# At most four row gathers open in a one-core expert-retrieval layer

### What is the reference?

```
h = x + W_out [ RMSNorm(attention(q, k, v)), conv(c) ]      # [q|k|v|c] = RMSNorm(x) W_in
xn = RMSNorm(h)
experts, gates = top 16 of (k1 scores + k2 scores), per head  # 8 x 16 = 128 per token
act = gelu(sum_d u_tab[experts] * xn)                         # 128 dot products per token
y   = h + sum_k (gates * act)_k * v_tab[experts]_k            # 128 weighted rows per token
```

### Which lines change?

Pool gets one more wait ahead of each gather. The gathers of u and v are numbered in the order in which Pool issues them (`place`, with `at_place` as its inverse), and before gather number p Pool waits until gather number p - 4 has landed. The rings, the order of the gathers, the waits on used rows and all other engines stay as they were.

```diff
+FLYING = 4
...
+            def place(kind, n):
+
+                if kind == "u":
+                    return n + max(0, n - LAG)
+                return n + min(n + LAG + 1, CHUNKS * ROWS)
+
+            def at_place(p):
+
+                alternate = 2 * CHUNKS * ROWS - LAG
+                if p < LAG:
+                    return "u", p
+                if p >= alternate:
+                    return "v", p - CHUNKS * ROWS
+                n, kind = divmod(p + LAG, 2)
+                return ("v", n - LAG) if kind else ("u", n)
+
             def gather(kind, c, e):
 
                 n = row_of(c, e)
                 before = n - RING[kind]
+                here = place(kind, n)
+                assert at_place(here) == (kind, n)
+                if here >= FLYING:
+                    hold(pool, *landed(*at_place(here - FLYING)), pool_passed)
                 if before >= 0 and kind == "u":
                     hold(pool, dotted, before + 1, pool_passed)
                 elif before >= 0 and in_side(before // ROWS, before % ROWS):
```

### What did one profiled run look like?

The page is one execution under the profiler, slowest core; times in us unless marked ns, Lnnn a source line. Parts: engine busy times, 40 slices in busy tenths (PEclk is TensorE's granted clock), DMA queues, the critical chain, the costliest instruction groups (busy, mean ns, idle before and its releaser), DMA issues.

```text
span 3098.2 us, 30074 instructions
## 1 busy us (share of the span) xinstructions
PE 2677.4 (86%) x7609; PEld 1207.1 (39%) x7609; DVE 2153.0 (69%) x5205; ACT 866.3 (28%) x2032; POOL 2007.7 (65%) x2062
## 2 busy tenths in 40 slices
PE   8999679878897889879997999789987999777777
PEld 4455334423352334324452445334442445222223
DVE  1161895788659875889569975989578975954443
ACT  2233132113321342125311442136312542111111
POOL 1000177677777777677777777677767777777775
PEclk9999889999999999999999999999999999999999
DMA  6112499999999999999999999999999999999999
GB/s 240 30 32 72 157 385 398 398 385 410 408 409 380 400 408 409 384 399 410 407 406 377 410 408 409 387 396 400 410 392 394 396 385 409 385 402 410 409 409 365
DMA packets 320463, 1121.47 MB, mean 362 GB/s; under 512 B 36465, under 2 KB 44681, under 8 KB 320296
## 3 DMA queue, kind: packets, MB, share of 16 engines
q0 software_dynamic: 294912, 1073.87, 88.1%
q1 hardware_dynamic: 25384, 45.72, 4.2%
HBM read 1111.01 MB, written 8.45 MB: 361 GB/s over the span
## 4 chain that ended last, share of the span: by engine, by line
PE 29%; DVE 19%; issue 14%; DMA 14%; POOL 11%; ACT 1%; POOLq 0%; ACTq 0%; DVEq 0%
PE psum L1405 19%; DMA ring_v<-in_peer_v,experts 8%; DVE ring_u L1696 7%; POOL ring_u L1306 6%; DMA ring_u<-in_peer_u,experts 6%; POOL ring_v L1306 5%; PE psum L964 3%; PE psum L943 2%; DVE acc L1652 1%; PE psum L1337 1%; DVE top_i L1070 1%; DVE relu_z L1073 1%; DVE top_i L1081 1%; DVE relu_z L1153 1%; PE psum L1363 1%
## 5 line engine op out<-in xcount | busy, mean ns | idle before, releaser
L1405 PE MATMUL psum<-ring_v,diag 128*128 128x512 f32 x4076 | 1961.3, 607 | 356.5 <-DMA ring_v<-in_peer_v,experts 263.6
L1696 DVE CUSTOM_DVE_ANT_0 ring_u<-ring_u,psum 128x1024 f32<-128x1024 f32 x1024 | 1242.5, 1216 | 623.0 <-DMA ring_u<-in_peer_u,experts 620.7
L1306 POOL DMA_INDIRECT ring_u<-in_peer_u,experts x1024 | 1012.4, 989 | 750.6 <-issue 594.8
L1405 PEld LDWEIGHTS psum<-ring_v,diag 128*128 128x128 f32 x4076 | 711.2, 191 | 1353.1 <-issue 970.4
L1306 POOL DMA_INDIRECT ring_v<-in_peer_v,experts x1024 | 984.5, 961 | 328.0 <-issue 279.0
L1540 ACT ACTIVATE diag<-ident,weights 128x128 f32<-128x128 f32 x1019 | 368.8, 393 | 914.7 <-PE psum L1405 739.8
L478 PE MATMUL psum<-w_sb,xnT 128*128 128x512 f32 x560 | 246.5, 598 | 0.0
L1652 DVE SCALAR_TENSOR_TENSOR acc<-conv_in,taps,acc 128x128 f32<-128x128 f32 x840 | 239.4, 346 | 0.3
L478 PEld LDWEIGHTS psum<-w_sb,xnT 128*128 128x128 f32 x560 | 106.3, 192 | 127.5 <-issue 124.0
L964 PEld LDWEIGHTS psum<-actT,w_kept 128*128 128x128 f32 x1024 | 129.9, 192 | 47.4 <-issue 47.4
L964 PE MATMUL psum<-actT,w_kept 128*128 128x128 f32 x1024 | 130.3, 275 | 0.0
(11 more groups left out here) (188 smaller groups left out, 1536.6 us busy)
## 6 DMA issues: line engine op xcount, KB each, us to landing
ring_u<-in_peer_u,experts POOLq DMA_INDIRECT x1024, 8.3
ring_v<-in_peer_v,experts POOLq DMA_INDIRECT x1024, 8.3
w_sb<-in_w_in SPq DMA_DIRECT2D x4, 2048.0 KB, 19.6
x_in<-in_x SPq DMA_DIRECT2D x8, 512.0 KB, 4.4
w_kept<-in_w_out SPq DMA_DIRECT2D x1, 4096.0 KB, 13.6
h_res<-in_x SPq DMA_DIRECT2D x8, 512.0 KB, 7.0
w_kept<-in_peer_wq SPq DMA_DIRECT2D x1, 4096.0 KB, 13.9
wo_sb<-in_w_out SPq DMA_DIRECT2D x1, 4096.0 KB, 12.7
```

Source lines behind the costliest of these rows:

```text
L1306: nc.gpsimd.indirect_dma_start(ring[kind][:, at, :], None, peer_u[0] if kind == "u" else peer_v[0], bass.IndirectOffsetOnAxis(S.experts[c ...
L1405: last = nc.tensor.matmul(y_ps[:, j * BANK:(j + 1) * BANK], diag[:, e % DIAGS, :], ring["v"][:, n % RING["v"], j * BANK:(j + 1) * BANK], s ...
L1696: nc.vector.tensor_tensor_reduce(out=row, in0=row, in1=hn, scale=1.0, scalar=0.0, op0=ALU.mult, op1=ALU.add, accum_out=dots[:, e:e + 1]).t ...
```

### How long did it take before?

| | |
|---|---|
| time, median of 3 | 3102.16 us (3100.42 to 3102.26) |
| the profiled execution: its time, its span | 3100.04 us, 3098.2 us |
| PE busy | 2677.4 us (86%) |
| DVE busy | 2153.0 us (69%) |
| Pool busy | 2007.7 us (65%) |
| ACT busy | 866.3 us (28%) |
| gathers: bytes, share of the 16 DMA engines' span | 1073.87 MB, 88.1% |
| DVE idle before the dot of a u row, ended by the landing | 620.7 us |
| PE idle before the matmul of a v row, ended by the landing | 263.6 us |

### Faster or slower?

The kernel now needs 22.8% more time.

The changed kernel takes 3810.19 us (median of 8, 3801.47 to 3813.72) against 3102.13 us (3100.42 to 3103.76): a ratio of 1.228, 95% interval 1.2266 to 1.2293. It is slower by 708 us.

The account below looks back on a forecast made before the run. The prediction took a stream of 2048 gathers as the bound: a loop of four at 6.0 us gives 2048 x 1.50 = 3072 us instead of 2721, +350 us, less a little; likeliest 3430 us, range 3230 to 3580 us.

Parts of the forecast that it names:

- What bounds the kernel: From 365 to 3086 us all work hangs on 2048 row gathers of 512 KB: 2721 us, 1.33 us each.
- the pace of one gather in 1.24 us: In settled stretches Pool issues a gather every 1.24 us (0.94 busy, 0.30 idle) and never waits; about eight are open.
- the size of the round: Loop of four on Pool: landing 5.2 plus wake 0.8 is 6.0 us, so 1.50 us a gather, not 1.33; +350 us.
- the chance of a short landing: Shortest landing, 4.5 us, would make a loop of 5.3 us, 1.33 us a gather; a little was taken off for it.
- The landing: Issue to landing with few gathers open: 4.5 to 6.3 us, median 5.5; 5.2 taken, as evenly spaced issues land sooner.
- The wake: Pool's time from an ended wait to the next gather: 0.81 us after a dot at the stream's start, taken as 0.8.
- costs nothing that I can see: The second wait ahead of each gather on Pool was itself given no cost.
- The way to an unchanged time: Landing in 4.3 us or wake in 0.3 us keeps DMA full: about 3090 us; chances: faster 0.05, same 0.04.
- stalls of before would hide in part: Some of today's stalls, which make 1.33 out of 1.3 us a gather, hide in the slower stream; others stay.

### Why was the prediction wrong?

The direction was right (0.91 on slower); the forecast was 3430 us with 3580 as the upper end, and the kernel takes 3810, a loss of 708 us where about 330 were forecast.

**The main cause of the outcome** is the loop that the limit closes: issue, landing, Pool's wake, issue. Only four gathers fit into one round, and a round lasts 6.72 us, so a gather comes every 1.68 us instead of every 1.33. This is shown three ways. With the same wait set 14 gathers back the kernel takes 3102.92 us, a ratio of 1.0004 to the kernel before, so a wait that holds nothing up is free. With limits of 1, 2, 3, 4, 5 and 6 the times are 10,977, 5822, 4511, 3810, 3307 and 3136 us. And the whole growth of the span, 718 us, stands in Pool's account, as 821 us of new waits on landings less some 145 us of old waits on used rows, with 88 us more of idle time without a named cause and 46 us less of busy time.

**What bounds the kernel** was read rightly: a stream of 2048 gathers from 365 us to the end. The first gather starts at 364.64 us in the changed kernel and the end comes 12 us after the last one, as before. All of the slower stream lay on the path. That nothing else is on it holds only for the changed kernel (DMA has 59% of the chain, PE 2%, DVE under 1%); in the kernel before, the chain also runs through PE (29% of the span) and DVE (19%). And the pace of one gather in 1.24 us, at which Pool was said never to wait, was that of a short stretch: from 800 to 1500 us the mean is 1.33 us, and over the whole stream some six gathers are open (8.4 us to landing), not eight. Neither entered the sum, which went by 1.33 us.

**The step that failed** is the size of the round, "5.2 + 0.8 = 6.0 us, with a landing somewhat under the median because the issues come evenly spaced". It measured 6.72 us. An error of 0.72 us in a round of four is 0.18 us in each of 2048 gathers, about 370 us, which is nearly all of the 380 that are missing; the forecast had also been set some 20 us below its own sum for the chance of a short landing. Term by term, as means over the 2044 rounds of the trace:

| us | forecast | measured |
|---|---|---|
| issue to landing | 5.2 | 5.75 (median 5.7) |
| landing to the issue that it frees | 0.8 | 0.98 (median 0.89) |
| round of four | 6.0 | 6.72 |

- The landing carries most of it, 0.55 us. The forecast went below the median of the start of the stream (5.5 us) on the argument of even spacing. The issues are not even, but that explains little: the 132 gathers of the changed kernel that came two even steps behind others (each within 0.2 us of 1.68) landed after 5.65 us on average, median 5.5. Close followers do land later (6.08 us if issued at most 1.3 us after the gather before, 4.55 us if over 3.5 us after it), and with four open most are close enough. The start of the stream was a load like that of the changed kernel (a gather every 1.60 us, 333 GB/s, against 1.68 us and 316 GB/s), so its 5.5 us was the nearest row, and no row called for less.
- The wake was set at 0.8 us, and the added wait at nothing beyond it ("costs nothing that I can see"). The 0.8 us is right for one wait: Pool starts 0.81 us after a dot of DVE that it waited for, and 0.80 us after a landing where only one wait stands ahead of the gather. But the change puts the new wait ahead of the older one on the used row, and passing that too makes the wake 0.89 us. In a round of four 0.1 us is some 50 us of the kernel. The rest, 0.09 us on average, comes mostly from landings that Pool answers late because it is still at another gather, or has to wait for a used row as well.
- The way to an unchanged time, by which short queues would bring the landing to 4.3 us, did not come about. Alone a gather does land in 4.2 us, and with two open in 4.3, but with four it is 5.7. As many steps as gathers may be open take 5.18, 5.32, 6.06, 6.72, 7.2 and 8.1 us for one to six; with six open this is more than landing and wake (6.8 and 0.9 us), so the loop alone no longer sets the pace there.
- That stalls of before would hide in part was right: Pool's waits on used rows fell from 205 to about 60 us. It could not make up for the round.

What stays open is why the packets of a gather take 1.8 us of the 16 DMA engines' time when one or two are open and 1.33 us when about six are. The runs show that they do, and that they fill 0.82 of that time with three open; they do not show where in the packets the time goes, nor how much of the longer landing it explains.

### What carries over to other kernels?

A limit on open transfers is a loop, and its rate is the number open over the round trip, wake of the issuing engine included; compare that with the engine time of one transfer before you choose the number. The comparison is only a lower bound: 6.72 over 1.33 us asks for just over five, yet the round grew with the fifth, and 512 KB gathers of 1.33 us needed a limit above six to lose nothing (six cost 1.1%, five 6.5%, four 22.8%). Read the round trip at the depth that is to be run, not from the shortest landing of a trace, since it grew from 5.2 us alone to 6.7 us with four open; and a shorter time to landing is no gain in itself, as it fell from 8.3 to 5.7 us here while the stream slowed down.

### What did the runs show that was not expected?

- The cost of a gather in DMA time depends on how many are open: share times bytes over rate gives 1.8 us with one or two, 1.62 with three, 1.49 with four, 1.33 with the rings alone as the limit.
- TensorE's clock followed the stream down. From 800 to 1500 us the mean granted clock was 1.00 in the kernel before, 0.95 with four open, 0.90 with three, 0.78 with two and 0.61 with one, between the full level (2.4 GHz) and half of it (1.2 GHz), with PE busy 607, 531, 467, 428 and 297 of the 700 us. The mean matmul of a v row went from 607 ns to 638 with four open and 1075 with one open. It cost nothing here: PE has 2% of the chain with four open.
- A wait on Pool that holds nothing up is free on each of some 2000 gathers (ratio 1.0004). But such a wait costs 0.1 us where it stands behind one that does hold Pool up: from the landing to the gather that it frees it is 0.80 us with one wait and 0.89 us with two. Whether the other order of the two waits would win that back was not run.
